# Weight rings of seven plus seven single places, bias tables in the index stage, woven layer ends, fused norms, and VectorE for the low parts

**Profiler page.** One profiled execution on the slowest core, in us unless ns is written; L12 is line 12 of the kernel. 1 busy time (PEld: TensorE's weight loads), 2 busy tenths in 40 slices (PEclk: granted clock), 3 DMA queues, 4 the chain that ended last, 5 costly groups with the idle time before them and its releaser, 6 DMA issues.

```text
span 2146.9 us, 20800 instructions
## 1 busy us (share of the span) xinstructions
PE 1797.3 (84%) x7694; PEld 1349.4 (63%) x7694; DVE 858.6 (40%) x1511; ACT 791.3 (37%) x1488; POOL 589.7 (27%) x291
## 2 busy tenths in 40 slices
PE   4787998777897997759887777666999959999997
PEld 3555666455665665548663555555777748888885
DVE  5444234532352345271484534552335322221402
ACT  2223445611234456323222333444545333444411
POOL 5310222112412221122220011003454442444440
PEclk9889899887998998868988888888999979999998
DMA  5311121012312211222131112002333323333220
GB/s 158 84 39 40 41 58 40 30 40 61 89 30 69 59 50 40 60 79 55 35 80 49 30 30 69 1 15 74 98 89 97 97 71 89 98 96 94 95 89 39
DMA packets 196691, 137.25 MB, mean 64 GB/s; under 512 B 12204, under 2 KB 180784, under 8 KB 196592
## 3 DMA queue, kind: packets, MB, share of 16 engines
q1 hardware_dynamic: 192944, 125.55, 20.9%
q0 software_dynamic: 3648, 10.38, 1.6%
HBM read 131.71 MB, written 4.20 MB: 63 GB/s over the span
## 4 chain that ended last, share of the span: by engine, by line
PE 69%; DVE 14%; ACT 8%; issue 4%; POOL 3%; DMA 2%; SPq 0%; ACTq 0%; DVEq 0%
PE proj L1298 41%; PE proj L1294 12%; POOL weights_rounded L1240 3%; PE attn_out L1464 3%; PE score L1421 2%; PE score L1484 2%; PE turned_probs L1450 1%; DVE z L2015 1%; PE proj L1484 1%; ACT weights_rounded L1758 1%; DVE small L2014 1%; PE attn_out L1484 1%; PE proj L1304 1%; DVE weights L2171 1%; PE turned_probs L1484 1%
## 5 line engine op out<-in xcount | busy, mean ns | idle before, releaser
L1240 POOL TENSOR_TENSOR weights_rounded<-weights,weights_rounded 128x1024 fp32r<-128x1024 f32 (+1 forms) x237 | 561.9, 2388 | 1465.4 <-ACT weights_rounded L1758 1465.3
L1298 PE MATMUL proj<-hT_high,weights_rounded 128*128 128x512 f32 x2336 | 787.3, 411 | 58.7 <-POOL weights_rounded L1240 38.7
L1298 PEld LDWEIGHTS proj<-hT_high,weights_rounded 128*128 128x128 f32 x2336 | 458.7, 196 | 188.3 <-issue 56.9
L1298 PE MATMUL proj<-hT_low,weights_rounded 128*128 128x512 f32 x1168 | 470.9, 403 | 0.0
L1294 PE MATMUL proj<-weights_rounded,hT_high 128*128 128x512 f32 (+1 forms) x640 | 223.7, 425 | 77.8 <-POOL weights_rounded L1240 31.3
L1758 ACT ACTIVATE weights_rounded<-weights 128x1024 fp32r<-128x1024 f32 (+1 forms) x237 | 232.0, 1006 | 127.4 <-DMA weights<-in_w_out 61.3
L1298 PEld LDWEIGHTS proj<-hT_low,weights_rounded 128*128 128x128 f32 x1168 | 230.2, 197 | 49.5 <-issue 3.6
L1294 PEld LDWEIGHTS proj<-weights_rounded,hT_high 128*128 128x128 f32 x640 | 135.4, 217 | 115.7 <-issue 47.6
L1502 ACT ACTIVATE tg<-proj 128x512 f32<-128x512 f32 x66 | 39.5, 598 | 260.8 <-PE proj L1298 260.8
L1450 PE MATMUL turned_probs<-constants,probs 128*128 128x128 f32 x320 | 62.5, 297 | 55.2 <-ACT probs_T L1648 55.1
L1464 PE MATMUL attn_out<-probs_T,V 128*64 128x128 f32 (+1 forms) x560 | 90.3, 297 | 0.0
(11 more groups left out here) (367 smaller groups left out, 2462.6 us busy)
## 6 DMA issues: line engine op xcount, KB each, us to landing
weights<-in_w_in SPq DMA_DIRECT2D x113, 512.0 KB, 4.1
weights<-in_w_out SPq DMA_DIRECT2D x24, 512.0 KB, 3.9
weights<-in_w_ffn_gate SPq DMA_DIRECT2D x22, 512.0 KB, 3.8
weights<-in_w_ffn_up SPq DMA_DIRECT2D x22, 512.0 KB, 3.8
weights<-in_w_ffn_down SPq DMA_DIRECT2D x22, 512.0 KB, 3.6
weights<-in_w_in SPq DMA_DIRECT2D x20, 256.0 KB, 3.1
h_tok<-in_x SPq DMA_DIRECT2D x4, 512.0 KB, 11.7
x_spill<-h_tok POOLq DMA_DIRECT2D x4, 512.0 KB, 4.2
```

What stands on the lines that cost most here:

```text
L1240: nc.gpsimd.tensor_tensor(piece_view(WR, p, "raw"), piece_view(W, p, "raw"), piece_view(WR, p, "high"), ALU.subtract).then_inc(w_low, 1)
L1298: mm = nc.tensor.matmul(ps[:, :], w_[:, k, c0:c0 + P], x_[:, k, :], start=first, stop=last)
```

**Old kernel.**

| what | value |
|---|---|
| time, median of 3 runs | 2148.43 us (2148.17 to 2148.49) |
| the profiled execution, its time | 2148.73 us |
| its span in the profile | 2146.9 us |
| PE busy | 1797.3 us, 84% of the span |
| DVE busy | 858.6 us, 40% |
| ACT busy | 791.3 us, 37% |
| POOL busy | 589.7 us, 27% |
| PE's share of the chain of work that ended last | 69% (DVE 14%, ACT 8%, POOL 3%) |

**Reference program.**

```python
def first_block(x, ...):
    h = _layernorm(x, ln_in_g, ln_in_b)
    for layer in range(2):
        proj = h @ w_in[layer]                       # 1024 x 4100
        ya = differential(proj) * silu(ag)           # 4 heads x 2 maps
        yb = forgetting(proj) * silu(bg)             # 4 heads
        yc = stick_breaking(proj) * silu(cg)         # 4 heads
        h = _layernorm(ALPHA * h + concat(ya, yb, yc) @ w_out[layer], ln_g[layer], ln_b[layer])
    return h

def second_block(x, ...):
    h = rms_norm(x, attn_norm)
    proj = h @ w_in_2                                # 1024 x 7176
    score = sum_over_heads(relu(iq @ ik.T) * iw)     # 8 index heads, causal
    sel = top_k(score, 128)
    o_a = softmax(q @ k[sel].T * scale + rel_bias[bucket(distance)]) @ v[sel]
    o_b = hgrn2_mixer(...)
    o_c = mla_attention(...)
    x = x + (g_a * (o_a @ up_a) + g_b * (o_b @ up_b) + g_c * (o_c @ up_c)) @ w_out_2
    h = rms_norm(x, ffn_norm)
    x = x + (silu(h @ w_gate) * (h @ w_up)) @ w_down
    return rms_norm(x, final_norm)
```

**Modification.** The rings get seven raw and seven high places in the attention layers (four of them in the space of the bias tables, which are written later), and a wide slab takes any four single places instead of four in a row. The one-hot rows and the bias tables are made in the index stage of the second block, one table group per index item. The index items run from the longest tile to the shortest; top-k leaves flags, and the masks are put into the tables with predicated copies in the recurrent mixer's stage. At the layer ends the turning of rows, the norms and the first wide projections of the next layer alternate tile by tile. Normalisations take two VectorE operations instead of three, or one instead of two. The small loads at the start are issued by ScalarE's queue instead of GpSimd's. All low parts of weights are subtracted by VectorE instead of GpSimd.

```diff
-RAW_RING, HIGH_RING = [SLOT * i for i in range(6)], [SLOT * i for i in range(6, 10)]
+IN_POOL, IN_BIAS = [SLOT * i for i in range(POOL_SLOTS)], [BIAS_AT + SLOT * i for i in range(4)]
+RINGS_1 = IN_POOL[0:7], IN_POOL[7:10] + IN_BIAS
+RINGS_FRONT = IN_POOL[0:6], IN_POOL[6:10]
+RINGS_MIX = IN_POOL[0:4], IN_POOL[8:10]
...
         for q in range(n):
+            at = {}
+            for ring, on in zip(("raw", "high"), state["rings"]):
+                if ring == "raw" or split:
+                    at[ring] = on[state[ring] % len(on)]
+                    state[ring] += 1
...
-        for _ in range(2):
-            if state["bias"] < len(tables) and not only_block1:
...
+        if state["bias"] < len(tables) and n < len(items) and items[n]["kind"] == "I":
...
+        if l < DEPTH - 1:
+            for t in range(NT):
+                second_half(t)
+                if t == 2:
+                    open_values(l + 1)
+                if t >= 2:
+                    turn_rows(t - 2, layer=l)
+                steps.append(("ln", (l, t)))
+            value_tiles(l + 1, 0)
+            turn_rows(2, layer=l)
+            value_tiles(l + 1, 1)
+            turn_rows(3, layer=l)
+            value_tiles(l + 1, 2, 3)
...
+            sparse_values(0)
+            turn_rows(1, layer=l, norm=1)
+            steps.append(("ln", (l, 3)))
+            norm(2)
+            mixer_values(0)
+            sparse_values(1)
+            turn_rows(2, layer=l, norm=2)
...
     its = [dict(kind="I", head=h, tile=t, K=P * (t + 1), maps=1, unit=None, after=0)
-           for t in range(1, NT) for h in range(IDX_HEADS)]
+           for t in range(NT - 1, 0, -1) for h in range(IDX_HEADS)]
...
+            jobs.append((lambda: steps.extend([("masked", t) for t in range(NT)]), 0, 0))
...
         @block.gpsimd
-                elif op == "split":
-                    p = pieces[arg]
-                    pool.wait_ge(w_high, p["nth"])
-                    nc.gpsimd.tensor_tensor(piece_view(WR, p, "raw"), piece_view(W, p, "raw"),
-                                            piece_view(WR, p, "high"), ALU.subtract).then_inc(w_low, 1)
...
         @block.vector
-                link(nc.vector.tensor_scalar(h_tok[:, t, :], src, mv[:, 0:1], lnv[:, 1:2], ALU.subtract, ALU.mult))
-                link(nc.vector.tensor_tensor(h_tok[:, t, :], h_tok[:, t, :], rows[:, 0, :], ALU.mult))
-                nc.vector.tensor_tensor(h_tok[:, t, :], h_tok[:, t, :], rows[:, 1, :], ALU.add).then_inc(ln_done, 1)
+                link(nc.vector.scalar_tensor_tensor(h_tok[:, t, :], src, mv[:, 0:1], rows[:, 0, :], ALU.subtract, ALU.mult))
+                dve.wait_ge(rstd_done, nth)
+                nc.vector.scalar_tensor_tensor(h_tok[:, t, :], h_tok[:, t, :], lnv[:, 1:2], rows[:, 1, :],
+                                               ALU.mult, ALU.add).then_inc(ln_done, 1)
...
-                    link(nc.vector.tensor_scalar(buf[1], buf[0], STRUCK / 2, NEG, ALU.is_gt, ALU.mult))
-                    link(nc.vector.tensor_tensor(buf[1][:, K - P:K], buf[1][:, K - P:K], negb[:, 0, :], ALU.add))
+                    link(nc.vector.tensor_scalar(unchosen[t], buf[0], STRUCK / 2, None, ALU.is_gt))
+                elif op == "masked":
...
                     for h in range(4):
-                        link(nc.vector.tensor_tensor(b_at(h, t), b_at(h, t), buf[1], ALU.add))
+                        o = b_at(h, t)
+                        if t == 0:
+                            link(nc.vector.tensor_tensor(o, o, negb[:, 0, :], ALU.add))
+                        else:
+                            link(nc.vector.copy_predicated(o, unchosen[t], struck_out.to_broadcast([P, P * (t + 1)])))
...
+                elif op == "split":
+                    p = pieces[arg]
+                    dve.wait_ge(w_high, p["nth"])
+                    nc.vector.tensor_tensor(piece_view(WR, p, "raw"), piece_view(WF, p, "raw"),
+                                            piece_view(WR, p, "high"), ALU.subtract).then_inc(w_low, 1)
```

More of the change, by code:

```diff
@@ L239, in plan, with new_rings @@
     stages = [("scores", 0), ("soft1", 0), ("soft2", 1), ("soft3", 2), ("trans", 3), ("pv", 4)]
-    state = dict(lo=0, n=0, fin=0, rings=(RAW_RING, HIGH_RING), raw=0, high=0, after=("ln_in", NT - 1), bias=0,
-                 squared=None, mid=None)
-    tables = [(h, t) for h in range(4) for t in range(NT)]
+    state = dict(lo=0, n=0, fin=0, rings=RINGS_1, raw=0, high=0, after=("ln_in", 1), bias=0, squared=None, mid=None)
+    def new_rings(rings):
+        state["rings"], state["raw"], state["high"] = rings, 0, 0
+    tables = [(h, t) for h in range(4) for t in range(-1, NT)]
     def tick():
@@ L254, in tick @@
                     steps.append(("topk", it["tile"]))
-        for _ in range(2):
-            if state["bias"] < len(tables) and not only_block1:
[L257 to L262, removed]
+        if state["bias"] < len(tables) and n < len(items) and items[n]["kind"] == "I":
+            h, t = tables[state["bias"]]
+            if t < 0:
+                state["shifted"] = group("bias_rows", head=h)
+            else:
+                steps.append(("bias_ends", group("bias", head=h, tile=t, rows=state["shifted"])))
+            state["bias"] += 1
         if state["squared"] is not None:
@@ L324, in wide_tiles, with open_values, value_tiles @@
             group("T", i, N=512, K=KD, tile=t, **kw)
-    for t in range(NT):
-        steps.append(("ln_in", t))
-        if t:
-            turn_rows(t - 1)
+    values = {}
+    def open_values(l):
+        values["av"] = slab("av", wide=True, cols=512, layer=l)
+    def value_tiles(l, *tiles):
+        wide_tiles(values["av"], tiles, dst=("V", 0), layer=l)
+    steps.extend([("ln_in", 0), ("ln_in", 1)])
+    open_values(0)
+    turn_rows(0)
+    for t in range(NT):
+        value_tiles(0, t)
+        if t + 1 < NT:
+            if t + 2 < NT:
+                steps.append(("ln_in", t + 2))
+            turn_rows(t + 1)
     for l in range(DEPTH):
[L331 to L334, removed]
         if l == 0:
@@ L442, in plan, with second_half @@
         wo = slab("wo", wide=True, cols=512, layer=l, half=1)
-        for t in range(NT):
+        def second_half(t):
             wide_tiles(wo, (t,), dst=("resid", 1), src="y", layer=l)
[L445 to L448, removed]
-                if t >= 2:
-                    turn_rows(t - 2, layer=l, norm=t - 2)
-            elif t:
-                turn_rows(t - 1, layer=l)
@@ L453, in plan, with norm, sparse_values, mixer_values @@
-        if final_layer:
-            steps.append(("norm", dict(tile=NT - 1, nth=NT - 1)))
-            turn_rows(NT - 2, layer=l, norm=NT - 2)
+        def norm(t):
+            steps.append(("norm", dict(tile=t, nth=t)))
+        if l < DEPTH - 1:
[3 more added lines that the diff above has]
+                    open_values(l + 1)
+                if t >= 2:
+                    turn_rows(t - 2, layer=l)
[5 more added lines that the diff above has]
+            value_tiles(l + 1, 2, 3)
+        elif only_block1:
+            for t in range(NT):
+                second_half(t)
+                steps.append(("ln", (l, t)))
+        else:
+            second_half(0)
+            steps.append(("ln", (l, 0)))
+            second_half(1)
+            steps.append(("ln", (l, 1)))
+            norm(0)
+            second_half(2)
+            turn_rows(0, layer=l, norm=0)
+            steps.append(("ln", (l, 2)))
+            norm(1)
+            second_half(3)
+            first_of_second = dict(av=slab("avw", cols=136), hi=slab("hi", wide=True, cols=512))
+            def sparse_values(t):
+                group("T", first_of_second["av"], N=136, K=KD, tile=t, dst=("av", 0))
+            def mixer_values(t):
+                wide_tiles(first_of_second["hi"], (t,), dst=("V", 512))
+            sparse_values(0)
[5 more added lines that the diff above has]
+            turn_rows(2, layer=l, norm=2)
+            norm(3)
+            mixer_values(1)
+            sparse_values(2)
+            turn_rows(3, layer=l, norm=3)
+            mixer_values(2)
+            sparse_values(3)
+            mixer_values(3)
@@ L456, in plan @@
     if not only_block1:
-        second(steps, groups, slabs, items, units, state, slab, used, group, turn_rows, wide_tiles, weave, flush)
+        second(steps, groups, slabs, items, units, state, slab, used, group, turn_rows, wide_tiles, weave, flush, new_rings)
     place_splits(steps, groups, slabs, pieces)
@@ L501, in place_splits, with second @@
     steps[:] = out
-def second(steps, groups, slabs, items, units, state, slab, used, group, turn_rows, wide_tiles, weave, flush):
+def second(steps, groups, slabs, items, units, state, slab, used, group, turn_rows, wide_tiles, weave, flush, new_rings):
     l = DEPTH
@@ L508, in second @@
     steps.append(("angles", 0))
[L509 to L513, removed]
+    new_rings(RINGS_FRONT)
     for c in range(4):
@@ L948, in norm_rows @@
```

(70 more changed lines are left out.)

102 lines of the change are left out of this document (38 added, 64 removed).

**Forecast.** TensorE was taken to set the time, busy 1797.3 of 2146.9 us. Gains of 45 + 30 + 10 less 30 lost (25 index stage, 5 probabilities) gave 55 us, about 2093; 8 more gave 2085 us, range 2035 to 2135.

**Effect.** Change in run time: -3.2%.

| what | before | after |
|---|---|---|
| time, median | 2148.3 us | 2080.06 us (2076.8 to 2082.9, 4 runs) |
| ratio to before, 95% interval | | 0.9682 (0.9665 to 0.9699) |
| the profiled execution, its time and span | 2148.73, 2146.9 us | 2082.9, 2081.1 us |
| PE busy | 1797.3 us | 1776.8 us |
| PE not busy (span less busy) | 349.6 us | 304.3 us |

The kernel became 68 us faster. In the spans, TensorE's idle time shrank by 45.3 us and its busy time by 20.5 us; TensorE runs as many instructions as before (7694), so the second figure goes with the higher granted clock, 0.919 against 0.905 on average.

The account below looks back on a forecast made before the run.

Parts of the forecast that it names:

- Low parts, 45 us: TensorE's waits for low parts of weights, 73.5 us, and of turned rows: deeper rings and quicker subtraction win 45 us back.
- The half time: Low parts of weights: VectorE should take about half as long as GpSimd's 2509 ns for 1024 columns; part of the 45 us.
- Woven ends and the start, 30 us: Layer ends and start: weaving value tiles in wins some 30 us of waits for turned rows and at the start.
- 10 us from the clock: TensorE's granted clock, 0.62 at the worst layer end: fewer gaps there win another 10 us.
- The index stage, 25 us lost: Index stage, VectorE already busy 44.02 of 54 us: tables, one-hot rows and largest top-k queue there, 25 us lost.
- VectorE's own operations no longer slowed by GpSimd, 8 us: VectorE's operations throughout: without GpSimd slowing them, perhaps 8 us more won, taking 2093 to 2085 us.
- Slower, at 2178 us: Low parts behind top-k and softmax: 90 us lands on TensorE's path, only 60 us won; chance of slower 0.10.

**Why the forecast met the time, and where its steps failed.**

The forecast was 2085 us within 2035 to 2135; 2080.06 us was measured. The total was met, but partly by luck: of the sum's steps one was too large, one had the wrong sign, one left out the gain of a move, and they made up for each other.

The main cause of the 68 us: from the first scores of layer 0 to the last scores of layer 1 the changed kernel is 84.4 us quicker, 56.5 us of it less idle time of TensorE, and some 16 us are given back behind that. Three parts of the change brought the gain, each measured by itself. Deeper rings for the weights (seven raw and seven high places instead of six and four) are worth 31.6 us: with the layer ends in their old order the kernel took 2103.39 us with rings of 7+7 and 2134.98 with 6+4. Moving the bias tables is worth 26.0 us: leaving them out saves 40.2 us where they stood before (2147.67 to 2107.46) and 14.2 where they stand now (2080.06 to 2065.89). The woven order at the layer ends, in which norms, the turning of rows and the next projections alternate, is worth 23.3 us (2080.06 against 2103.39 with the old order). Against this, VectorE in GpSimd's place for the low parts of weights (what is left of a weight when its rounded high part is taken off) costs 15.0 us: with GpSimd subtracting again the changed kernel takes 2065.07 us.

These four come to 65.9 us, but they are not independent. In the kernel before, VectorE's subtractions cost 31.0 us, in the changed kernel 15.0; and in the old order with VectorE, 40.3 us of TensorE's waits stand behind top-k, so part of the 23.3 us is VectorE's own cost avoided. The run without tables in the index stage spent some 4 us on setting them to zero, so the move may be worth nearer 22 us than 26. The fused norms, the single places for wide slabs, the masks' new place and the start were not run by themselves.

- *Low parts, 45 us, from deeper rings and from a subtraction in half the time.* The rings did their part (31.6 us). The half time did not: a piece did take 1222 ns instead of 2509, yet the subtractions take their place in VectorE's list of steps, where they come late themselves and hold up others. This step failed in sign. In the kernel before, moving the subtractions to VectorE and nothing else made the time 31.0 us longer, with three waits of 57.0 us in all behind the three top-k passes. In the changed kernel a wait of 18.26 us stands behind VectorE's own wait for a small ScalarE result and the work on the angles; with GpSimd subtracting it is 7.9 us. All waits for low parts differ by only 5.7 us (32.4 against 26.7), so much of the 15.0 us is other VectorE work that comes later. At the start the quicker subtraction did help: the first scores come 6.7 us earlier than with GpSimd. Before, GpSimd waited for nothing but ScalarE.
- *Woven ends and the start, 30 us, and 10 us from the clock.* This was too large: 23.3 us were measured for the order, with whatever the clock gives in it. The waits that the step named did shrink: for turned rows from 11.4 to 2.7 us at the end of layer 0 and from 23.5 to 2.6 at the end of layer 1. The start gave nothing; the first scores come 2.7 us later although the deeper rings (6.9 us there) and the quicker subtraction help. The small loads went to ScalarE's queue, and there they hold up the normalisation. ScalarE's lines at the start of the kernel after, and TensorE's longest wait there:

```profile
7.03 0.38 ACTq L1684 DMA_DIRECT2D constants<-in_constants  x1
...
24.12 0.93 ACTq L1702 DMA_DIRECT2D small<-in_rel_bias  x2
25.10 0.29 ACT L1705 ACTIVATE small<-small 128x1 f32<-128x1 f32 x1 [17.87 <-issue]
...
32.86 0.76 PE L1317 MATMUL proj<-weights_rounded,hT_high 128*128 128x512 f32 x1 [18.24 <-DVE hT_low L1878]
```

  From 7.03 to 25.05 us ScalarE issued 24 small transfers, and the second tile's normalisation had to wait for it. With GpSimd subtracting, TensorE's wait there is still 16.2 us, so it is not VectorE's subtractions. The loads as the cause are read from the trace; the start was not run by itself.
- *The index stage, 25 us lost to tables, one-hot rows, the largest top-k and, in the mixer's stage, masks.* The tables cost 14.2 us there (some 18 without the zeroing). What the forecast left out is the other side: the 40.2 us that they had cost in layer 0. It was visible before, as layer 0's attention took 335.5 us and layer 1's 295.4 with the same work but for the tables. The waits that name the tables, 19.9 us, are half of it; the other half is TensorE's own time on them, as it was busy 24.2 us less in that attention without them. In the stretch with the index stage TensorE has more idle time (without the tables 77 of 323 us, against 32 of 295 in layer 0's attention), and there the same matmuls cost less. The masks show in the trace: they keep VectorE for 8.7 us in the recurrent mixer's stage, TensorE waits 9.3 us where it waited 0.6, and the stretch from the first latent to the first sparse scores takes 119.5 us instead of 109.7. That was not run by itself.
- *VectorE's own operations no longer slowed by GpSimd, 8 us.* They did become much quicker: in the kernel before with only the subtractions moved to VectorE, VectorE's busy time less the subtractions is 1023.4 - 274.3 = 749.1 us, against 858.6. These 109.5 us are mostly off TensorE's path: up to the last norm of layer 1 that run was 6.9 us ahead, while it did the subtractions too. The 8 us cannot be told apart from the rest of the engine's price, which came out as a loss.
- *Slower, at 2178 us, if low parts stand behind top-k and softmax.* The mechanism is real: the subtractions on VectorE, put into the kernel before by themselves, gave 2178.67 us. That this is the forecast's figure too is chance, as that was reckoned for the whole change. In the changed kernel the other parts outweighed the loss.

**What to carry to other kernels.**

Before work is moved to a faster engine, look at what stands in front of it in that engine's order: a subtraction twice as quick made the kernel 15 to 31 us slower, since it queued behind top-k passes of about 16 us and more in one kernel, and behind other work of VectorE in the other. Two stages that do the same work but for one part are a free experiment in the trace: their difference (40.1 us here) told the price of that part. The waits that named it told half; the rest was TensorE's own work on it, which costs less where TensorE has idle time. And a deeper ring can be worth 31.6 us although the waits that name it in the attention stretches differ by only a few us.

**What the runs showed of the hardware.**

VectorE operations with two operands in SBUF were slowed by GpSimd's subtractions far beyond their own length. The rotation's addition of 512 columns took 1844 ns on average before and 692 ns when GpSimd made no subtractions; with GpSimd subtracting again in the changed kernel it took 1598. In the trace before, the nine of the sixteen additions that ran beside a subtraction took 2739 ns on average, the other seven 692. The subtraction that writes the low part of turned rows, with one operand in PSUM, took 684 and 687 ns, and those beside a GpSimd subtraction were no longer than the others (682 and 685 ns before). Two operands are not needed for it: of the angles' operations with one tensor operand, 512 columns in SBUF, the three that ran beside GpSimd's subtractions in that run took 2508 ns on average, three others 428. The lines before, and the same two after:

```profile
L1831 DVE TENSOR_TENSOR qk<-tg,raw 128x512 f32<-128x512 f32 x16 | 29.5, 1844 | 0.6
L1837 DVE TENSOR_TENSOR hT_low<-proj,hT_high 128x512 fp32r<-128x512 f32 x32 | 20.9, 684 | 40.0 <-ACT hT_high L1567 39.9
```

```profile
L1878 DVE TENSOR_TENSOR hT_low<-proj,hT_high 128x512 fp32r<-128x512 f32 x32 | 21.2, 687 | 33.4 <-ACT hT_high L1586 33.3
...
L1872 DVE TENSOR_TENSOR qk<-tg,raw 128x512 f32<-128x512 f32 x16 | 11.1, 692 | 0.6
```

By the Trainium skill, page "SBUF — State Buffer", section "Who interferes with whom", a VectorE instruction with two SBUF inputs contends with a GpSimd instruction that reads SBUF, and one with at most one SBUF input, outside the two-port modes, does not; the trace agrees, with 1844 against 692 ns for the first kind and 684 against 687 for the second.

The issue of small transfers occupied ScalarE for 18.0 us (24 of them, 0.75 us each on average), and its next activation started only behind them, after 17.87 us.
